# Entering three later feed-forwards with x times modulation, and applying the norm's root to the products of the first two chunks

**Trace summary.** The page is one execution under the profiler, slowest core; times in us unless marked ns, Lnnn a source line. Parts: engine busy times, 40 slices in busy tenths (PEclk is TensorE's granted clock), DMA queues, the critical chain, the costliest instruction groups (busy, mean ns, idle before and its releaser), DMA issues.

```text
span 1662.0 us, 29412 instructions
## 1 busy us (share of the span) xinstructions
PE 1608.9 (97%) x11138; PEld 1557.3 (94%) x11138; DVE 1110.8 (67%) x1942; ACT 678.6 (41%) x913; POOL 144.9 (9%) x196
## 2 busy tenths in 40 slices
PE   5999999989999999999999999999999989999998
PEld 3999999978889999999999999989999889999997
DVE  4788876654546888866788886566677768743333
ACT  3444422434325434322544432266666534444223
POOL 0000000031010100000000000003122000000000
PEclk8999999999999999999999999999999999999999
DMA  9666656675334666556466655554232334544342
GB/s 315 177 189 177 189 161 169 197 202 191 126 101 139 194 188 182 173 159 171 126 196 182 188 166 173 170 172 156 92 114 84 109 102 139 164 127 126 105 124 88
DMA packets 349452, 261.88 MB, mean 158 GB/s; under 512 B 15305, under 2 KB 326978, under 8 KB 349378
## 3 DMA queue, kind: packets, MB, share of 16 engines
q1 hardware_dynamic: 326178, 191.09, 39.8%
q0 software_dynamic: 18432, 67.12, 12.7%
q10 hardware_dynamic: 4768, 2.62, 0.5%
HBM read 257.65 MB, written 3.15 MB: 157 GB/s over the span
## 4 chain that ended last, share of the span: by engine, by line
PE 88%; DVE 5%; ACT 2%; SPq 2%; issue 1%; DMA 1%; POOL 1%; DVEq 0%; POOLq 0%; ACTq 0%
PE bank L1547 25%; PE bank L1549 25%; PE bank L1548 24%; PE bank L1701 2%; PE bank L1565 1%; DVE w_lo L993 1%; PE bank L1577 1%; PE bank L1715 1%; PE bank L1716 1%; PE bank L1706 1%; SPq L508 1%; PE bank L1688 1%; POOL bias L593 1%; ACT w_hi L636 1%; DMA first_ada<-in_ada_w 1%
## 5 line engine op out<-in xcount | busy, mean ns | idle before, releaser
L993 DVE TENSOR_TENSOR w_lo<-w_raw,w_hi 128x2048 fp32r<-128x2048 f32 (+1 forms) x188 | 391.3, 2081 | 317.5 <-ACT w_hi L636 316.1
L1547 PE MATMUL bank<-xh,w_hi 128*128 128x384 f32 x1568 | 533.4, 340 | 4.6 <-DVE w_lo L993 3.4
L1549 PE MATMUL bank<-xh,w_lo 128*128 128x384 f32 x1568 | 524.6, 335 | 0.0
L1548 PE MATMUL bank<-xl,w_hi 128*128 128x384 f32 x1568 | 524.3, 334 | 0.0
L636 ACT ACTIVATE w_hi<-w_raw 128x2048 fp32r<-128x2048 f32 (+1 forms) x188 | 325.5, 1731 | 271.4 <-PE bank L1549 262.9
L1547 PEld LDWEIGHTS bank<-xh,w_hi 128*128 128x128 f32 x1568 | 294.4, 188 | 9.7 <-issue 7.1
L1548 PEld LDWEIGHTS bank<-xl,w_hi 128*128 128x128 f32 x1568 | 294.6, 188 | 0.4
L1549 PEld LDWEIGHTS bank<-xh,w_lo 128*128 128x128 f32 x1568 | 294.3, 188 | 0.0
L1016 DVE SCALAR_TENSOR_TENSOR acc<-ada,cond,acc 128x256 f32<-128x256 f32 x644 | 283.3, 481 | 9.8
L1547 PE MATMUL bank<-gg,w_hi 128*128 128x384 f32 x768 | 261.3, 340 | 0.0
L1549 PE MATMUL bank<-gg,w_lo 128*128 128x384 f32 x768 | 258.5, 337 | 0.0
(11 more groups left out here) (203 smaller groups left out, 1622.1 us busy)
## 6 DMA issues: line engine op xcount, KB each, us to landing
w_raw<-in_ffn_w SPq DMA_DIRECT2D x176, 512.0 KB, 5.0
ada<-in_ada_w POOLq DMA_DIRECT2D x128, 512.0 KB, 4.0
w_raw<-in_mix_w_in SPq DMA_DIRECT2D x56, 512.0 KB, 4.6
w_raw<-in_ffn_w SPq DMA_DIRECT2D x64, 384.0 KB, 3.7
w_raw<-in_ffn_w SPq DMA_DIRECT2D x64, 320.0 KB, 4.1
first_ada<-in_ada_w SPq DMA_DIRECT2D x8, 1024.0 KB, 12.7
w_raw<-in_mix_w_out SPq DMA_DIRECT2D x16, 512.0 KB, 4.6
bias<-in_na_rpb SPq DMA_DIRECT2D x16, 96.0 KB, 7.2
```

The lines of the kernel that those rows point to most:

```text
L993: nc.vector.tensor_tensor(w_lo[slot][:, 0:size], w_raw[slot][:, 0:size], w_hi[slot][:, 0:size].bitcast(F32), ALU.subtract).then_inc(s_lo, 1)
L1547: nc.tensor.matmul(out, ah, bh, start=first, stop=False)
L1548: nc.tensor.matmul(out, ah, bl, start=False, stop=False)
L1549: return nc.tensor.matmul(out, al, bh, start=False, stop=last)
```

**Timings so far.**

| what | value |
|---|---|
| time, median of 3 runs | 1665.34 us (1663.64 to 1665.82) |
| the profiled execution: its time, its span | 1663.64 us, 1662.0 us |
| PE (TensorE matmul) busy | 1608.9 us, 97% of the span |
| DVE (VectorE) busy | 1110.8 us, 67% |
| ACT (ScalarE) busy | 678.6 us, 41% |
| share of the chain of waits that is PE | 88% |

**Task.**

```python
def rms_norm(x, g):
    y = x * lax.rsqrt(jnp.mean(x * x, axis=-1, keepdims=True) + EPS)
    return y * g

def modulated_norm(x, g, mod, j):
    shift, scale = mod[:, 3 * j][:, None, :], mod[:, 3 * j + 1][:, None, :]
    return rms_norm(x, g) * (1 + scale) + shift

def swiglu(h, w1, w2):                      # w1: 1024 x 5632, w2: 2816 x 1024
    a, b = jnp.split(h @ w1, 2, axis=-1)
    return (jax.nn.silu(a) * b) @ w2

def half_ffn(x, mod, j, g, w1, w2):
    return x + 0.5 * gate_of(mod, j) * swiglu(modulated_norm(x, g, mod, j), w1, w2)
# layer 0: half_ffn, attention and Fourier mixer, half_ffn
# layer 1: half_ffn, gated linear recurrence (HGRN2), half_ffn;  then a last rms_norm
```

**Modification.** It concerns the three feed-forward stages other than the first (the third, fourth and sixth stage). The stage before writes x times modulation, split in high and low part, as each tile of x gets its last residual; the shift stands beside it in two further columns. The first two chunks multiply those 386 columns, with the norm's own small matmuls between the tiles of the first. VectorE multiplies the products by the root, and the products of the shift columns enter as a bias in silu (ScalarE) and in the gate product (VectorE). The normed x is formed meanwhile, tile by tile, over the buffers that the second chunk has read, and is used from the third chunk on. One pair of the conditioning matrix moves from each of the third and fourth stage to the fifth, since the first two chunks of a changed stage carry none. The last products of the mixer with attention go to banks 4 and 5.

The diff, cut to its core (the sections are, in order: tiles, ScalarE, VectorE, TensorE):

```diff
+TX = T + 2
...
-        xh = sb("xh", [P, KT, T], F32R)
+        xh = sb("xh", [P, KT, TX], F32R)
-        xl = sb("xl", [P, KT, T], F32R)
+        xl = sb("xl", [P, KT, TX], F32R)
+        rbs = sb("rbs", [P, T])
+        sab = sb("sab", [P, 2, 2, 2])
...
-        n_pairs = [14, 14, 14, 14, 4, 4]
+        n_pairs = [14, 14, 13, 13, 6, 4]
+        RAW_ENTRY = {s: i for i, s in enumerate([s for s in range(1, n_stages) if STAGES[s][0] == "ffn"])}
+        w1_pairs = {s: min(n_pairs[s], FT // 2 - (s in RAW_ENTRY)) for s in ffn_no}
...
+            def raw_hi(m, k):
+
+                if k == 0:
+                    act.wait_ge(s_mod, m + 2)
+                    nc.scalar.activation(xh[:, :, T:TX], prm[:, prm_tile(m, 0):prm_tile(m, 0) + KT, :], ACT.Copy)
+                act.wait_ge(s_x, 8 * m + k + 1)
+                for cnd, a, b in GROUPS:
+                    last = nc.scalar.activation(xh[:, k, a:b], x[:, k, a:b], ACT.Copy, scale=mod_a[:, k, cnd:cnd + 1])
+                last.then_inc(s_mh, 1)
+
+            def raw_tiles(m, a, b):
+                for k in range(a, b):
+                    squares(m, k, k + 1)
+                    if m in RAW_ENTRY:
+                        raw_hi(m, k)
+
+            def shifted(m, k):
+                for cnd, a, b in GROUPS:
+                    last = nc.scalar.activation(xh[:, k, a:b], xf[:, k, a:b], ACT.Identity,
+                                                bias=prm[:, prm_tile(m, 0) + k, cnd:cnd + 1])
+                last.then_inc(s_xh, 1)
+
+            def raw_norm(m):
+                squares(m, KT - 1, KT)
+                raw_hi(m, KT - 1)
+                act.wait_ge(s_ms, m + 1)
+                nc.scalar.activation(rr[:, :], ps[6][:, 0:2 * TB], ACT.Sqrt, bias=lb[:, 5, 0:1]).then_inc(s_rs, 1)
+                act.wait_ge(s_used, BASE[m])
+                n = BASE[m] + 1
+                split_hi(n, n // 2, n % 2, chunk_size(n))
+                act.wait_ge(s_rb, m + 1)
+                nc.scalar.activation(rbs[:, :], rb[:, 0:T], ACT.Copy).then_inc(s_rbs, 1)
...
+                def entry():
+
+                    m, first = s, 2 * RAW_ENTRY[s]
+
+                    def raw_silu(slot):
+                        act.wait_ge(s_ar, first + slot + 1)
+                        for cnd, a, b in GROUPS:
+                            last = nc.scalar.activation(silu_a[slot][:, a:b], silu_a[slot][:, a:b], ACT.Silu,
+                                                        bias=sab[:, slot, 0, cnd:cnd + 1])
+                        last.then_inc(s_sa, 1)
+
+                    def next_weights(slot):
+                        act.wait_ge(s_used, n0 + slot + 1)
+                        split_hi(n0 + slot + 2, n0 // 2 + 1, slot, KT * 256)
+
+                    def gated_hi(slot):
+                        act.wait_ge(s_gm, g0 + slot + 1)
+                        nc.scalar.activation(gg[:, slot, 0, :], g_raw[slot][:, :], ACT.Copy).then_inc(s_gh, 1)
+
+                    def normed_hi(k):
+                        act.wait_ge(s_xr, 8 * m + k + 1)
+                        if k < KT - 1:
+                            act.wait_ge(s_xrd, (KT - 1) * RAW_ENTRY[s] + k + 1)
+                        else:
+                            act.wait_ge(s_used, n0 + 2)
+                        shifted(m, k)
+
+                    next_weights(0)
+                    raw_silu(0)
+                    for k in range(3):
+                        normed_hi(k)
+                    gated_hi(0)
+                    normed_hi(3)
+                    normed_hi(4)
+                    next_weights(1)
+                    normed_hi(5)
+                    raw_silu(1)
+                    normed_hi(6)
+                    normed_hi(7)
+                    gated_hi(1)
...
+                if s + 1 in RAW_ENTRY:
+                    for d in range(KT - 1):
+                        w2_next(d)
+                        if d:
+                            raw_tiles(s + 1, d - 1, d)
+                    raw_tiles(s + 1, KT - 2, KT - 1)
+                    act.wait_ge(s_used, BASE[s + 1] - 1)
+                    next_hi(BASE[s + 1] - 2)
+                    return
...
+                    raw_tiles(s + 1, 2 * i, 2 * i + 2)
...
+            def raw_lo(m, k):
+
+                if k == 0:
+                    dve.wait_ge(s_mh, 8 * RAW_ENTRY[m] + 1)
+                    nc.vector.tensor_tensor(xl[:, :, T:TX], prm[:, prm_tile(m, 0):prm_tile(m, 0) + KT, :],
+                                            xh[:, :, T:TX].bitcast(F32), ALU.subtract)
+                dve.wait_ge(s_mh, 8 * RAW_ENTRY[m] + k + 1)
+                for cnd, a, b in GROUPS:
+                    last = nc.vector.scalar_tensor_tensor(xl[:, k, a:b], x[:, k, a:b], mod_a[:, k, cnd:cnd + 1],
+                                                          xh[:, k, a:b].bitcast(F32), ALU.mult, ALU.subtract)
+                last.then_inc(s_ml, 1)
+
+            def raw_tiles(m, a, b):
+                if m in RAW_ENTRY:
+                    for k in range(a, b):
+                        raw_lo(m, k)
+
+            def scaled(m, k, root):
+                for cnd, a, b in GROUPS:
+                    last = nc.vector.scalar_tensor_tensor(xf[:, k, a:b], x[:, k, a:b], mod_a[:, k, cnd:cnd + 1],
+                                                          root[:, a:b], ALU.mult, ALU.mult)
+                    if k == 0 and a == 0:
+                        last.then_inc(s_xs, 1)
+                last.then_inc(s_xr, 1)
+
+            def low(m, k):
+
+                dve.wait_ge(s_xh, 8 * m + k + 1)
+                for cnd, a, b in GROUPS:
+                    last = nc.vector.scalar_tensor_tensor(xl[:, k, a:b], xf[:, k, a:b],
+                                                          prm[:, prm_tile(m, 0) + k, cnd:cnd + 1],
+                                                          xh[:, k, a:b].bitcast(F32), ALU.add, ALU.subtract)
+                last.then_inc(s_xl, 1)
+
+            def raw_norm(m):
+                raw_lo(m, KT - 1)
+                dve.wait_ge(s_rs, m + 1)
+                nc.vector.reciprocal(rr[:, :], rr[:, :]).then_inc(s_ri, 1)
+                n = BASE[m] + 1
+                split_lo(n, n % 2, chunk_size(n))
+                dve.wait_ge(s_rbs, RAW_ENTRY[m] + 1)
...
+                def entry():
+
+                    def raw_scale(slot):
+                        dve.wait_ge(s_used, n0 + slot + 1)
+                        a, b = ps[2 * slot], ps[2 * slot + 1]
+                        nc.vector.tensor_tensor(silu_a[slot][:, :], a[:, 0:T], rbs[:, :], ALU.mult)
+                        nc.vector.tensor_copy(sab[:, slot, 0, :], a[:, T:TX])
+                        nc.vector.tensor_tensor(g_raw[slot][:, :], b[:, 0:T], rbs[:, :], ALU.mult)
+                        nc.vector.tensor_copy(sab[:, slot, 1, :], b[:, T:TX]).then_inc(s_ar, 1)
+
+                    def raw_gate(slot):
+                        dve.wait_ge(s_sa, g0 + slot + 1)
+                        for cnd, a, b in GROUPS:
+                            last = nc.vector.scalar_tensor_tensor(g_raw[slot][:, a:b], g_raw[slot][:, a:b],
+                                                                  sab[:, slot, 1, cnd:cnd + 1], silu_a[slot][:, a:b],
+                                                                  ALU.add, ALU.mult)
+                        last.then_inc(s_gm, 1)
+
+                    def gated_lo(slot):
+                        dve.wait_ge(s_gh, g0 + slot + 1)
+                        nc.vector.tensor_tensor(gg[:, slot, 1, :], g_raw[slot][:, :], gg[:, slot, 0, :].bitcast(F32),
+                                                ALU.subtract).then_inc(s_gl, 1)
+
+                    scaled(s, 0, rbs)
+                    scaled(s, 1, rbs)
+                    raw_scale(0)
+                    split_lo(n0 + 2, 0, KT * 256)
+                    scaled(s, 2, rbs)
+                    scaled(s, 3, rbs)
+                    raw_gate(0)
+                    low(s, 0)
+                    low(s, 1)
+                    scaled(s, 4, rbs)
+                    low(s, 2)
+                    scaled(s, 5, rbs)
+                    gated_lo(0)
+                    low(s, 3)
+                    scaled(s, 6, rbs)
+                    low(s, 4)
+                    scaled(s, 7, rbs)
+                    low(s, 5)
+                    raw_scale(1)
+                    split_lo(n0 + 3, 1, KT * 256)
+                    low(s, 6)
+                    low(s, 7)
+                    raw_gate(1)
+                    gated_lo(1)
+
+                if late:
+                    entry()
...
+                if s + 1 in RAW_ENTRY:
+                    scales(s + 1)
...
+                if s + 1 in RAW_ENTRY:
+                    for d in range(KT - 1):
+                        w2_tile(d, d % 2, pa + n_w1 + d // 2 if looped and d < KT - 2 else None)
+                        if d:
+                            raw_tiles(s + 1, d - 1, d)
+                        if d > 1:
```

(122 more changed lines are left out.)

27 lines of the change are left out of this document (16 added, 11 removed).

**Predicted.** The prediction took TensorE (97% busy) to bound the kernel, so only its gaps and slow stretches could be won. Three entries gain 9 us, moved pairs and small operations return about 1.5 us: 1658 us, range 1653 to 1664.

**After the run.** Change in run time: +0.80%.

The changed kernel takes 1678.78 us (median of 7 runs, 1674.42 to 1685.62) against 1666.29 us of the kernel before (7 runs): a ratio of 1.0080, 95% interval 1.0061 to 1.0099. It is slower by 12.5 us. The forecast was 1658 us.

What follows compares the result with a forecast made beforehand.

Steps and rivals of the forecast that it cites:

- Where the forecast looked: Fourth stage's entry: first chunk starts at once, VectorE sets the pace, third chunk ends near 830.5 instead of 833.6, 3.1 us earlier.
- a wait of 2 to 3 us remains in the third chunk: Fourth stage: the seventh tile's low part is ready near 828.4, TensorE wants it at 825.8; the stall takes back part of the gain.
- 0.173 us per matmul: Fourth stage's entry: pace of the 16 low-part matmuls before the change, also used for 32 matmuls ending at 825.3.
- the gain that was forecast for the entries: Entries of the third, fourth and sixth stage: 9 us together, from 3.1 us at the fourth.
- I take the other two entries as equal: Third and sixth stage: each entry taken to gain as the fourth does, 3.1 us; 9 us for all three.
- off the path: Raw high and low parts, formed in the stage before a changed entry: claimed to lie off the path; no size given.
- The moved pairs: Two pairs moved to the recurrence stage: with the extra small operations they return about 1.5 us of the gain.
- The slower way that was named: Third-chunk stall about 6 us longer as ScalarE and VectorE wait tile by tile; each entry loses 3 us, 1674 us; slower overall 0.09.

**Why the prediction was wrong.**

The main cause of the loss is the row length of the tiles that hold the normed x. Two extra columns made it 386 floats instead of 384, and the matmuls that read those tiles became 2.0 ns slower on average, not only those of the first two chunks. Putting rows of 386 into the kernel before, with no other edit, took 1675.73 us against 1667.42, a ratio of 1.0046 (1.0027 to 1.0065), that is 7.7 us by the ratio; and it gave the same 155.64 us over 18 chunks of the first stage as the changed kernel, against 153.89 before. Rows of 400 floats in the changed kernel brought it down from a ratio of 1.0080 to 1.0031.

- **Where the forecast looked, it was right.** It worked out the entry of the fourth stage (its norm and first chunks), behind another feed-forward: TensorE starts on the first chunk at once, VectorE's list sets the pace, a wait of 2 to 3 us remains in the third chunk, and 3.1 us are gained. Measured: a wait of 2.49 us, and an entry of 44.46 us against 47.59, 3.1 us less. That it fits so closely is in part luck. The gain depends on the granted clock, which the forecast does not mention: before, it was 0.50 (1.2 GHz) from 805 to 810 us, while the first products ran, and in the changed kernel it stayed at 1.00 (2.4 GHz) through this entry. Of the five kernels measured with the new entry, three had the clock at 1.00 there and gained 3.1 to 3.2 us; in the other two it fell at the wait in the third chunk, and they gained 1.8 and 1.6 us.

- **The step that failed first: what the sum left out.** The forecast took 0.173 us per matmul after the change as before it, and let the change act only at three entries. The new shape of a tile acts on whatever reads the tile, here 4224 matmuls in four stages, the first, unchanged one among them. A cost of 2.0 ns (1.2%) per matmul makes an estimated 8.6 us, nearly as much as the gain that was forecast for the entries (9 us).

- **The step that failed next: "I take the other two entries as equal".** The gain of 3.1 us was taken over for the third and the sixth stage, which stand behind a mixer. Behind a mixer the entry got longer: 54.19 us against 51.69 at the third stage, 51.29 against 50.30 at the sixth. The forecast also put the raw parts (the high and low part of x times modulation) off the path, since they are formed in the stage before. The raw low part of the seventh tile is not: it stood on VectorE between the residual of the seventh tile and that of the last, at the third stage with 2.86 us of waiting for ScalarE. So the norm started late, TensorE stood still for 1.85 and 2.20 us in the first chunk, and its granted clock fell: at the third stage it was 0.50, that is 1.2 GHz, from 525 to 530 us, 0.97 on average over the next 5 us and 1.00 (2.4 GHz) after; at the sixth it was 0.66 on average from 1383 to 1388 us. Adding the last residual first and forming that raw part after it took the time from 1678.78 to 1672.68 us, and the entries to 48.90 and 48.28 us.

- **The moved pairs were a term of the right kind and perhaps too small.** One pair of the conditioning matrix went from each of the third and fourth stage to the fifth; with the small extra operations this was put at 1.5 us. Moved alone, the pairs took 2.8 us (ratio 1.0017, 1.0001 to 1.0033), and 2.0 us by the trace: 2.9 us more in the fifth stage, 0.9 us given back in the two feed-forwards. The interval, 0.2 to 5.5 us, holds the 1.5 us as well.

- **The slower way that was named was not the one that came.** It was a wait in the third chunk 6 us longer than forecast, which would have made 1674 us. That wait was 2.5 to 2.6 us in every kernel that has the new entries.

Together: 7.7 us (rows) + 2.8 us (pairs) + 0.4 us (three entries, +2.50 - 3.13 + 0.99) is 10.9 us of the measured 12.5 (medians) or 13.3 (ratio). Two things are counted twice in it: the first four chunks of each entry hold 1.2 us of the slower matmuls, and the entries of the third and fourth stage hold the 0.9 us that the pairs give back. Without them the entries come to 0.1 us and the sum to 10.6 us; the rest is within the intervals. With rows of 400 and the last residual put ahead of the seventh tile's raw low part, the kernel took 1666.41 us, a ratio of 0.9996 (0.9979 to 1.0013): the three entries are 5.0 us shorter together than before, the wait in the third chunk included, and the pairs and the 0.5 ns per matmul that rows of 400 still cost (an estimated 2.1 us over 4224 matmuls) use about that much up.

**What to carry to other kernels.**

Before adding a few columns to a tile, list all that reads it: a change of its row length is paid by each of those reads, far from the lines that the change is about. Pad the row to a round number of bytes and time one unchanged stage (rows of 1600 bytes took back most of the loss here), or keep the row length and put the extra columns in a tile of their own, which no run here tried. And when work is put "off the path" ahead of a norm, look at where it stands in each engine's order: an engine's list is itself the path when the last residual waits behind it.

**What the runs showed of the hardware that was not expected.**

The pace of a 384-column matmul depends on how long the rows are that hold the tiles of the normed x (in each partition, one row holds one tile). Over the same 18 chunks (864 matmuls) of the first stage:

| floats per row | bytes per row | 18 chunks, us | more per matmul, ns |
|---|---|---|---|
| 384 | 1536 | 153.89 | 0 |
| 400 | 1600 | 154.29 | 0.5 |
| 388 | 1552 | 155.32 | 1.7 |
| 386 | 1544 | 155.64 | 2.0 |

In these four lengths, the larger the power of two that divides the row, the less it costs (512, 64, 16 and 8 bytes).

The 2.0 ns are a mean over unlike tiles. In the changed kernel the matmuls on the second to the eighth tile start on average 174.9, 177.6, 176.7, 174.7, 176.2, 173.8 and 176.2 ns apart over these chunks, where the kernel before has 173.3 to 173.6 ns on each (the first tile is left out, since the background's turning matmuls stand there). With rows of 386 put alone into the kernel before, the seven numbers are the same to 0.1 ns. Since one matmul reads one tile, 384 floats side by side, this points to the place where a tile starts, and not to the distance between tiles as such; no run moved a tile without changing the row. Which unit of the memory or of TensorE does this was not tried. The Trainium skill, in "SBUF — State Buffer", section "Door 1: The DMA port swizzle", says that this memory has lines of 16 bytes, that consecutive accesses to one line run at full bandwidth, and that each access that crosses into a new line pays a penalty. Rows of 1552 bytes are 97 whole lines long, so every tile starts at the same place of a line as with rows of 1536 bytes, and the matmuls were still 1.7 ns slower: these lines alone do not account for it.

The granted clock did not always fall after the same wait. Stretches behind the 2.5 us wait in the third chunk of the fourth stage (columns busy us and instructions of PE, PEld, DVE, ACT, POOL, then granted clock, DMA share, GB/s), in the changed kernel and then with the last residual put ahead of the seventh tile's raw low part behind the mixers, an edit that leaves the fourth stage as it is:

```profile
...
840.00:845.00 5.00, 5.00 (x31) 5.00 (x30) 2.09 (x4) 2.82 (x3) 0.00 (x0) 1.00 0.74 205
...
```

```profile
...
835.00:840.00 5.00, 5.00 (x22) 5.00 (x21) 1.03 (x3) 2.81 (x3) 0.00 (x0) 0.66 0.75 204
...
```

It stayed at 1.00 in the one and was 0.66 on average over 5 us in the other, with 31 and 22 matmuls in the stretch. The entries of this stage, 44.46 and 46.00 us, differ by 1.5 us with it. The three other kernels with this entry fall in the same two groups: 44.45 and 44.39 us where the clock stayed at 1.00, and 45.80 us where it was 0.71 and 0.95 in the two stretches of 5 us that hold the wait and follow it.
